# Gated units ahead of projection and transform in the short input's first mixer, with loads in order of use

## The edit

The phase `start` keeps only the norm of tile 0. The gated units come first: tiles 1, 2 and 3 are squared, rooted and applied in unit 0; folding the weights (`wf_do`) moves behind units 6 and 7 (`WFDO`); the projections of the first half stand behind units 7 and 8, those of the second half behind units 9 to 12 with their folds; the transform products move from units 11 to 16 to units 14 to 16, twelve of the 16 at the very end. The squares of tiles 4 to 7 stand in units 6 to 8. SyncE loads tile 0 and the first weight piece, waits for the tile, and goes on tile by tile, each group of loads behind a wait for the one before; the folding weights come after tile 3, into buffers of their own (`WFF`) and no longer through the ring of staging buffers. The tables move from ScalarE's queue to SyncE's and get two semaphores, so that DVE's cast of `wsT` no longer waits for the later group (the convolution tables and the mask). The first output projection waits for DVE and ACT only ahead of the inner products that read what they wrote. The diff, without the declarations of the semaphores and `NWF`, the count of folding pieces in the staging ring, which falls from 3 to 0:

```diff
@@ -262,6 +262,8 @@
     FU, FV, FG0, FG2 = G_[0:4], G_[4:8], G_[8:12], G_[12:16]
     FEO = [HR[:, (4 + i) * WH:(4 + i) * WH + 1024].bitcast(F32) for i in range(4)]
     FE, FO = FEO[0:2], FEO[2:4]
+    WFF = [XTB[:, 0:1024], XTB[:, 1024:2048]] + \
+          [HR[:, 4 * WH + i * 2048:4 * WH + (i + 1) * 2048].bitcast(F32) for i in range(2)]
     TF = [[WFS[:, i * 512:(i + 1) * 512] for i in range(8)], WFP]
     WLA = [WSR[:, 0:1408].bitcast(BF16)] + [HR[:, i * 2816:(i + 1) * 2816] for i in range(3)]
     m_, e_ = outs("s", "fin", 1)
@@ -347,11 +349,12 @@
         return r0, r1, max(min(r, 128 - r) for r in range(r0, r1))
 
     ROUND = [(0,), (1,), (2,), (3,), (4, 6), (5, 7)]
-    SQUARE = {1: 3, 3: 4, 4: 6, 5: 5, 6: 7}
-    ROOT = {1: 3, 4: 4, 6: 5}
-    APPLY = {1: 3, 4: 4, 5: 6, 6: 5, 7: 7}
-    PROJ = {3: (6, 7), 6: (8, 12), 7: (9, 13), 8: (10, 14), 9: (11, 15)}
-    FOLD = {6: 0, 7: 1, 8: 2, 9: 3}
+    SQUARE = {6: (4,), 7: (6, 5), 8: (7,)}
+    APPLY = {0: (1, 2, 3), 7: (4, 6), 8: (5, 7)}
+    SUMS = {0: (1, 2), 1: (3,), 7: (4, 6), 8: (5, 7)}
+    WFDO = {6: range(0, 4), 7: range(4, 8)}
+    PROJ = {7: (0, 1, 2, 3), 8: (4, 5, 6, 7), 9: (8, 12), 10: (9, 13), 11: (10, 14), 12: (11, 15)}
+    FOLD = {9: 0, 10: 1, 11: 2, 12: 3}
 
     def rounds(t):
 
@@ -365,7 +368,7 @@
 
     def dft_tasks(u):
 
-        return {11: (0, 1), 12: (2, 3), 13: (4, 5), 14: (6, 7), 15: (8,), 16: range(9, 16)}.get(u, ())
+        return {14: (0, 1), 15: (2, 3), 16: range(4, 16)}.get(u, ())
 
     def units(ph):
         if ph.kind == "lin" or ph.kind == "mc":
@@ -624,23 +627,33 @@
         for pi, ph in enumerate(phases):
             if ph.kind == "start":
                 x_tile("p", 0, 0)
-                for g_ in range(NWF):
-                    eng.dma_start(out=WST[g_], in_=wfT_d[g_]).then_inc(*stage_in[g_].tick(g_))
-                eng.dma_start(out=SCRF[:, 0:1024], in_=wfT_d[3]).then_inc(*wft_in.tick("all"))
-                x_tile("p", 0, 1)
-                x_tile("p", 0, 2)
-                for i in range(3):
-                    stage_piece()
-                x_tile("p", 0, 3)
                 stage_piece()
-                x_tile("p", 1, 0)
-                stage_piece()
-                x_tile("p", 1, 2)
+                q.wait_ge(x_in[0], ("p", 0))
                 stage_piece()
                 stage_piece()
+                x_tile("p", 0, 1)
+                stage_piece()
+                q.wait_ge(x_in[1], ("p", 1))
+                x_tile("p", 0, 2)
+                for dst, src in ((gainbc[:, :], gainbc_d[:, :]), (bsbc[:, :], bsbc_d[:, :]),
+                                 (SCRF[:, 2560:3072], wsT_d[:, :]), (CDt[:, :], CD_d[:, :]), (W1[:, :], W1_d[:, :]),
+                                 (sgn[:, :], sgn_d[:, :])):
+                    eng.dma_start(out=dst, in_=src).then_inc(*const_in.tick("all"))
+                q.wait_ge(x_in[2], ("p", 2))
+                x_tile("p", 0, 3)
+                for i in range(4):
+                    stage_piece()
+                q.wait_ge(x_in[3], ("p", 3))
+                for i in range(4):
+                    eng.dma_start(out=WFF[i], in_=wfT_d[i]).then_inc(*wft_in[i // 2].tick("all"))
+                q.wait_ge(wft_in[0], "all")
+                x_tile("p", 1, 0)
+                x_tile("p", 1, 2)
                 x_tile("p", 1, 1)
                 x_tile("p", 1, 3)
-                stage_piece()
+                for dst, src in ((ccw[:, :], ccw_d[:, :]), (ccb[:, :], ccb_d[:, :]), (fcw[:, :], fcw_d[:, :]),
+                                 (fcb[:, :], fcb_d[:, :]), (maskt[:, :], maskd[:, 0, :])):
+                    eng.dma_start(out=dst, in_=src).then_inc(*const2_in.tick("all"))
             elif ph.kind == "ab":
                 ng = len(chunk_groups(ph.slab, ph.half))
                 if ph.slab == "s":
@@ -874,27 +887,11 @@
         for pi, ph in enumerate(phases):
             kind, slab = ph.kind, ph.slab
             if kind == "start":
-                for dst, src in ((gvec[:, :], gvec_d[:, :]), (CDt[:, :], CD_d[:, :])):
-                    eng.dma_start(out=dst, in_=src).then_inc(*g_in.tick("all"))
+                eng.dma_start(out=gvec[:, :], in_=gvec_d[:, :]).then_inc(*g_in.tick("all"))
                 eng.activation(out=RS[0][:, 0:1], in_=epsT[:, 0:1], func=AF.Ln).then_inc(*act_done.tick())
                 start_square(q, eng, 0)
-                for dst, src in ((gainbc[:, :], gainbc_d[:, :]), (bsbc[:, :], bsbc_d[:, :]),
-                                 (SCRF[:, 2560:3072], wsT_d[:, :]), (W1[:, :], W1_d[:, :]), (sgn[:, :], sgn_d[:, :])):
-                    eng.dma_start(out=dst, in_=src).then_inc(*const_in.tick("all"))
                 q.wait_own(act_done)
                 start_root(q, eng, 0)
-                for ct in range(8):
-                    b, n = plan.get(("bank", "wf", ct), (0, 0))
-                    q.wait_ge(pe_done, ("wf", ct))
-                    eng.copy(out=WFP[ct], in_=bank(b)).then_inc(*act_done.tick(("wfp", ct)))
-                for t in (1, 2):
-                    start_square(q, eng, t)
-                    start_root(q, eng, t)
-                    proj_evac(q, eng, 2 * t - 2)
-                    proj_evac(q, eng, 2 * t - 1)
-                for dst, src in ((ccw[:, :], ccw_d[:, :]), (ccb[:, :], ccb_d[:, :]), (fcw[:, :], fcw_d[:, :]),
-                                 (fcb[:, :], fcb_d[:, :]), (maskt[:, :], maskd[:, 0, :])):
-                    eng.dma_start(out=dst, in_=src).then_inc(*const_in.tick("all"))
             elif kind == "ab":
                 if slab == "s":
                     q.wait_ge(dve_done, ("end", pi - 1))
@@ -905,12 +902,9 @@
                         roll_root(pi, t)
                 for u in range(len(todo)):
                     if pi == 1:
-                        for i in {0: (4, 5), 4: (6, 7)}.get(u, ()):
-                            proj_evac(q, eng, i)
-                        if u in SQUARE:
-                            start_square(q, eng, SQUARE[u])
                         if u == 11:
                             q.wait_ge(const_in, "all")
+                            q.wait_ge(const2_in, "all")
                     norm_head(pi, u)
                     h = side(ph, u - 1)
                     if h is not None and h % 2 == 0:
@@ -938,8 +932,21 @@
                                    func=AF.Gelu_apprx_tanh).then_inc(*act_done.tick(("free", b, n)))
                     act_done.name(("uu", pi, u))
                     norm_tail(pi, u)
-                    if pi == 1 and u in ROOT:
-                        start_root(q, eng, ROOT[u])
+                    if pi == 1 and u == 0:
+                        for t in (1, 2, 3):
+                            start_square(q, eng, t)
+                            start_root(q, eng, t)
+                    if pi == 1:
+                        for ct in WFDO.get(u, ()):
+                            q.wait_ge(pe_done, ("wf", ct))
+                            eng.copy(out=WFP[ct], in_=bank(plan.get(("bank", "wf", ct), (0, 0))[0])).then_inc(
+                                *act_done.tick(("wfp", ct)))
+                        for t in SQUARE.get(u, ()):
+                            start_square(q, eng, t)
+                            if t >= 6:
+                                start_root(q, eng, t - 2)
+                            for i in {6: (0, 1, 2, 3), 7: (4, 5, 6, 7)}.get(t, ()):
+                                proj_evac(q, eng, i)
                     for k in dft_tasks(u) if pi == 1 else ():
                         if DFT_BY[k] == "act":
                             dft_evac(q, eng, act_done, k)
@@ -1230,17 +1237,6 @@
             if kind == "start":
                 q.wait_ge(g_in, "all")
                 first_apply(0)
-                for ct in range(8):
-                    b, n = plan.get(("bank", "wf", ct), (0, 0))
-                    q.wait_ge(act_done, ("wfp", ct))
-                    eng.tensor_scalar(out=WFS[:, ct * 512:(ct + 1) * 512], in0=bank(b), scalar1=gvec[:, ct:ct + 1],
-                                      scalar2=None, op0=ALU.mult).then_inc(*dve_done.tick(("free", b, n)))
-                dve_done.name("wfs")
-                first_apply(1)
-                first_apply(2)
-                q.wait_ge(const_in, "all")
-                eng.tensor_copy(out=wsT[:, :], in_=SCRF[:, 2560:3072]).then_inc(*dve_done.tick("wsT"))
-                q.wait_own(dve_done)
             elif kind == "ab":
                 todo = gated(ph)
                 nu = len(todo)
@@ -1274,6 +1270,12 @@
                                           in_=SQV[:, 0:ns * 128].rearrange("p (s d) -> p s d", d=128),
                                           axis=mybir.AxisListType.X, op=ALU.add).then_inc(
                             *dve_done.tick(("vred", pi, u)))
+                    if pi == 1 and u == 0:
+                        for t in APPLY[0]:
+                            first_apply(t)
+                        q.wait_ge(const_in, "all")
```

(62 more changed lines are left out.)

## The program it belongs to

```python
D_MODEL = 1024; BATCH = 8; SEQ = 2048; DEPTH = 2; DEC_BATCH = 1; DEC_SEQ = 16384
CHUNK = 128; D_A = 512; D_B = 512; D_C = 1024; D_FF = 2816

def mixer_ab(h, w_in, sgu_gain, w_s, b_s, w_out):
    p = h @ w_in
    u = jax.nn.gelu(p[..., :D_A]); v = jax.nn.gelu(p[..., D_A:2 * D_A]); f = p[..., 2 * D_A:]
    v = rmsnorm(v.reshape(Bn, S, A_HEADS, A_HEAD_DIM), sgu_gain)
    vc = v.reshape(Bn, S // CHUNK, CHUNK, A_HEADS, A_HEAD_DIM)
    s = jnp.einsum('hpq,bnqhd->bnphd', w_s, vc) + jnp.transpose(b_s)[None, None, :, :, None]
    a = u * s.reshape(Bn, S, D_A)                      # gated half
    fr = f.reshape(Bn, S, B_GROUPS, B_GROUP_DIM).astype(jnp.float32)
    ff = jnp.fft.fftn(fr, axes=(1, 3), norm='ortho').real.astype(h.dtype).reshape(Bn, S, D_B)
    return jnp.concatenate([a, ff], axis=-1) @ w_out   # Fourier half beside it

def trunk(x, ...):                # the same weights for both inputs
    for l in range(DEPTH):
        h = rmsnorm(x, norm_mix[l])
        x = x + (mixer_ab(h, ...) if l % 2 == 0 else mixer_c(h, ...))   # mixer_c: gated width-3 convolution
        h = rmsnorm(x, norm_ffn[l])
        x = x + conv_ffn(h, ...)  # up-projection, width-3 convolution, silu gate, down-projection
    return rmsnorm(x, final_norm)

def reference(x_prompt, x_sample, ...):   # (8, 2048, 1024) and (1, 16384, 1024)
    return trunk(x_prompt, ...), trunk(x_sample, ...)
```

## Baseline

| | before |
|---|---|
| median of 3 runs | 2995.29 us (2985.6 to 3003.39) |
| profiled execution | 3010.74 us |
| its span, slowest core (core 4) | 3009.2 us |
| spans of the eight cores | 2959.8 to 3009.2 us |
| PE busy, share of the span | 2865.0 us, 95% |
| DVE busy | 1855.4 us, 62% |
| ACT busy | 1567.8 us, 52% |
| POOL busy | 1056.3 us, 35% |
| moved by DMA | 486.90 MB, mean 162 GB/s |

### Profiler output for the unedited kernel

One profiled execution on the slowest core, in us unless ns is written; L12 is line 12 of the kernel. 1 busy time (PEld: TensorE's weight loads), 2 busy tenths in 40 slices (PEclk: granted clock), 3 DMA queues, 4 the chain that ended last, 5 costly groups with the idle time before them and its releaser, 6 DMA issues.

```text
span 3009.2 us, 62265 instructions; the slowest of 8 cores (2959.8 to 3009.2 us)
## 1 busy us (share of the span) xinstructions
PE 2865.0 (95%) x20608; PEld 1917.0 (64%) x20608; DVE 1855.4 (62%) x3727; ACT 1567.8 (52%) x2753; POOL 1056.3 (35%) x1380
## 2 busy tenths in 40 slices
PE   4888999999999989999999899999999999999998
PEld 3654666666666656666667776666666666666666
DVE  3744775585366667547635448856854657864973
ACT  3435664687345667547643425634641334653762
POOL 1554666565544467632211212312310001320321
PEclk9998889999999999999999999999999999999999
DMA  7267889657777689969976522222222212222332
GB/s 217 78 192 208 238 230 292 207 176 210 243 236 226 184 234 283 275 235 272 298 253 162 174 72 89 75 81 69 73 85 74 71 64 75 78 80 72 105 131 57
DMA packets 189562, 486.90 MB, mean 162 GB/s; under 512 B 21440, under 2 KB 67904, under 8 KB 188736
## 3 DMA queue, kind: packets, MB, share of 16 engines
q1 hardware_dynamic: 187520, 481.85, 53.0%
q10 hardware_dynamic: 1728, 1.07, 0.1%
HBM read 374.85 MB, written 108.00 MB: 160 GB/s over the span
## 4 chain that ended last, share of the span: by engine, by line
PE 78%; DMA 6%; DVE 5%; ACT 4%; issue 4%; POOL 2%; SPq 1%; ACTq 0%; DVEq 0%; POOLq 0%
PE PS L1896 37%; PE PS L1868 22%; PE PS L1920 8%; DMA XTB<-xtok_s 3%; PE PS L1942 2%; PE PS L1587 2%; PE PS L1606 1%; DMA P_s<-ZOB 1%; PE PS L1791 1%; DVE SCRF L1375 1%; PE PS L1803 1%; ACT SCRF L1005 1%; ACT ZOB L790 1%; PE PS L1712 1%; DVE BR L1188 1%
## 5 line engine op out<-in xcount | busy, mean ns | idle before, releaser
L1896 PE MATMUL PS<-HR,WBF 128*128 128x344 bf16 (+3 forms) x8448 | 1286.3, 314 | 13.7 <-DVE SCRF L1346 12.2
L1346 DVE SCALAR_TENSOR_TENSOR SCRF<-PS,fcw_t,SCRF 128x342 f32<-128x342 f32 (+3 forms) x2112 | 1073.1, 567 | 276.9 <-ACT SCRF L1005 275.2
L1896 PEld LDWEIGHTS PS<-HR,WBF 128*128 128x128 bf16 x8448 | 827.0, 98 | 455.2 <-issue 20.7
L1548 POOL TENSOR_TENSOR BR<-SCRF 128x341 bf16<-128x341 f32 (+2 forms) x528 | 439.1, 834 | 1258.6 <-ACT SCRF L990 1234.2
L1005 ACT ACTIVATE SCRF<-PS,fcb_t,fcw_t 128x342 f32<-128x342 f32 (+3 forms) x1056 | 614.3, 634 | 433.3 <-PE PS L1896 366.9
L1868 PE MATMUL PS<-BR,WBF 128*128 128x342 bf16 (+3 forms) x5040 | 757.2, 309 | 9.2 <-POOL WBF L1442 4.0
L1868 PEld LDWEIGHTS PS<-BR,WBF 128*128 128x128 bf16 x5040 | 492.1, 98 | 260.6 <-issue 12.2
L1320 DVE TENSOR_TENSOR XR<-PS,XR 128x342 f32<-128x342 f32 (+2 forms) x360 | 178.9, 511 | 509.6 <-PE PS L1868 509.5
L1920 PE MATMUL PS<-HR,WBF 128*128 128x343 bf16 (+4 forms) x2304 | 343.1, 308 | 8.2 <-DVE BR L1381 8.2
L1920 PEld LDWEIGHTS PS<-HR,WBF 128*128 128x128 bf16 x2304 | 222.4, 97 | 127.7 <-issue 13.5
L990 ACT ACTIVATE SCRF<-SCRF 128x341 f32<-128x341 f32 (+2 forms) x528 | 256.9, 487 | 25.4 <-DVE SCRF L1346 22.9
(11 more groups left out here) (151 smaller groups left out, 1936.0 us busy)
## 6 DMA issues: line engine op xcount, KB each, us to landing
WBF<-wd_up SPq DMA_DIRECT2D x132, 512.0 KB, 3.9
XTB<-xtok_s SPq DMA_DIRECT2D x128, 512.0 KB, 6.6
WSR<-up_w SPq DMA_DIRECT2D x88, 512.0 KB, 6.7
Z_s<-ZOB SPq DMA_DIRECT2D x128, 256.0 KB, 5.9
WBF<-wd_dn SPq DMA_DIRECT2D x44, 704.0 KB, 4.5
wd_up<-WBF SPq DMA_DIRECT2D x44, 512.0 KB, 7.7
WBF<-wd_mc SPq DMA_DIRECT2D x24, 768.0 KB, 4.5
WSR<-dn_w SPq DMA_DIRECT2D x32, 512.0 KB, 7.8
```

The costliest lines, as they stand in the source:

```text
L1346: eng.scalar_tensor_tensor(out=dst[:, 0:n_], in0=PS[:, b * 512 + tap:b * 512 + tap + n_], scalar=fw[:, tap, j:j + 1], in1=dst[:, 0:n_], op ...
L1548: eng.tensor_tensor(out=BIG[:, i, t0 - o0:t1 - o0], in0=SG[u % 2][:, 0:n_], in1=CV[u % 3][:, 0:n_], op=ALU.mult).then_inc(*pool_done.tick( ...
L1896: m = eng.matmul(bank(b, hn), lhsT=wb[:, hf * 1024 + c * 128:hf * 1024 + (c + 1) * 128], rhs=H[:, c, t0 - 1 - hb:t1 + 1 - hb], start=(c == ...
```

## Timing with the edit

About level: a run takes 0.45% less time than it did.

The changed kernel takes 2982.53 us (median of 18 runs, 2969.83 at the lowest), beside 2997.43 us for the kernel before on the same chip (18 runs). The ratio, like every count, median and mean of executions further down, leaves out the executions in which one or both groups of four cores (0 to 3, 4 to 7) ran far slower at a lower clock, 3 of the 18 before and 6 of the 18 after; the medians of the rest are 2990.6 and 2979.0 us. The ratio is 0.9955, with a 95% interval from 0.9935 to 0.9975, which is some 13 us.

A forecast was written before the change was run, and what follows sets the result against it. TensorE was taken as busiest in the first 186 us, with 49 us idle; only idle time could go. Terms 5 + 6 + 10 + 3 + 2 - 5 - 2 - 1 = 18 us gave 2977 us, range 2960 to 2993 us.

The forecast's parts named there:

- The first tile: Start of the chain: input tile 0, loaded with one weight piece, should land some 5 us earlier, a gain of 5 us.
- tiles 1 to 3: Square, sums, root and applies in a row inside unit 0: TensorE waits about 5 us longer, a loss of 5 us.
- the mask table: Its 9.3 us wait leaves the path, minus what other work hid: a gain of 6 us.
- The second, the clock: TensorE's granted clock in the first 186 us, 0.92 and 0.95 in the middle stretches: a gain of 3 us.
- Between 60 and 140 us: More work ready later, behind the units, where DVE trails in the kernel before: a gain of 10 us.
- The second half's tiles: Work for these tiles between units 8 and 9: a loss of 2 us.
- The output projection's later waits: The output projection, behind the transform, waits later for what it reads: 2 us returned.
- The transform at the end: The transform needs its tables one behind the other: a loss of 1 us.
- the outcome that had been given the smaller chance of the two: Whole kernel's time within 0.5% of before, chance 0.33, against 0.60 for faster by over 0.5%.

## Looking back

### Why the prediction was right in its direction and its range, and too high in its sum

The measured gain of some 13 us has two parts, about half and half. The first, 5 to 8 us, belongs to the change, and its main cause is that TensorE waits less in the second half of the mixer phase: behind 113 us it stood idle for 9.5 us in the kernel before and for 2.5 us in the changed one, most of it in waits for DVE. The second is not shown to belong to the change: the kernel before had a pair of cores at a granted clock of 0.81 for some 163 us in its profile, and 7 of its 15 executions beside the result took 2995 to 3013 us, where none of the changed kernel's 12 took more than 2984.2 us. That these 7 had such a pair, too, is argued from their times and was seen in the profiled execution alone.

**What the change itself gives: 5 to 8 us.** Where executions with such a stretch are left out, the changed kernel took 2984.3 us and the kernel before 2989.3 us beside it on one chip; on another, on which all executions had short pieces of it, 2993.7 and 3001.6 us. On the chip of the result the 8 quicker executions of the kernel before have a median of 2985.3 us and the changed kernel's 12 one of 2979.0 us. The output projection, the first work behind the phase, starts at 181.7, 179.0 and 179.9 us in three profiles of the changed kernel (means of the cores, 180.2 us together), and at 184.4 us in the profile before. TensorE's idle time up to that point fell from 48.9 to 43.4 us, and its busy time rose by 1.3 us, which makes up the 4.2 us; 0.8 us of them comes back right behind this point, in a wait inside the output projection's first products. By stretch (means over the eight cores, before and the three profiles after together): 32.5 and 32.1 us idle up to 57 us, 3.8 and 2.6 us up to 82 us, 3.0 and 6.1 us up to 113 us, 9.5 and 2.5 us behind 113 us. So all of the gain, and more, lies behind 113 us. There the waits for DVE's scaling of v ahead of the spatial product fell from 4.7 to 2.0 us, those for applies from 2.7 to 0.1 us, and the gap between the last transform product and the output projection from 1.7 us to nothing. The kernel before has applies of the second half's tiles, folds and gated units on DVE together there. Its chain of waits (core 4) is all DVE at this place; the chain of the changed kernel (core 6) is all TensorE:

```profile
115.92 4.18 DVE BR L1188 x8
120.10 0.61 DVE HR L1203
120.87 0.61 issue
121.48 0.69 DVE HR L1203
123.38 0.68 DVE vstat L1273
124.05 2.41 DVE XNB L1257 x4
```
```profile
118.26 3.45 PE PS L1647 x16
121.71 1.75 PE PS L1793 x16
123.46 1.75 PE PS L1805 x16
125.43 3.45 PE PS L1647 x16
```

That the separation of applies and folds closes these waits is read from the two chains; no run isolated it. One execution alone does not show so small a gain at its end: in the two profiled ones the six cores of the kernel before that never fell to 0.81 ended at 2968.7 us as a mean, at a mean clock of 0.990, and the eight of the changed kernel at 2973.6 us, at 0.988. Over several executions the mean of all cores was 6.3 us lower on one chip and 6.2 us lower on another.

**The first tile and tiles 1 to 3: 5 us won and 5 us lost, as forecast.** The prediction put 5 us on the first tile landing earlier and took 5 us off for tiles 1 to 3, normed in a row inside the first unit. The first tile did land 4.5 us earlier (10.4 against 14.9 us, medians of the cores), TensorE's first product came 4.3 us earlier, and the first unit 35 us earlier; TensorE's idle time up to 57 us stayed at 32 us. The kernel before had filled that time with folding weights and projections; the changed kernel fills it with units, and they wait in turn. On its profiled core TensorE waits, behind its first product, 6.3 us for root and apply of the first tile, 2.8 us for POOL's cast of the weights of u, 8.1 us for the squares of tiles 1 to 3, and 5.7 us for DVE, which is busy with the applies of tile 3. Tile 3 lands at 42.1 us where it had landed at 38.1 us, and its norm comes after that. The loads were not the only limit: with the waits between them taken out, tile 3 landed at 37.1 us and the output projection started at 178.4 us, 1.8 us earlier, because the chain went over to square, sums, root and apply of one tile after the other; the time without stretches at 0.81 was 2979.1 us, on another chip.

**The first step that failed, the mask table: 6 us forecast, nothing measured.** The prediction took a wait of 9.3 us out of the chain and counted two thirds of it. In the kernel before with this part of the change alone, unit 3's products started 15.5 us behind those of unit 0, against 15.6 us without it, the output projection started no earlier (186.2 against 184.7 us), and the ratio of the times was 1.003 (0.9999 to 1.0062). Root and apply of tile 3 end last there, whether the mask is waited for or not.

**The second, the clock: 3 us forecast as a gain, measured as a loss of about 2 us.** Up to the output projection the cores spent 14.9 us at 1.2 GHz before, as a mean, and 22.2, 20.5 and 22.6 us after. Of this 12.8 us fell in TensorE's busy time before and 16.9 us after, and a microsecond at half the clock costs half of one. The largest part of the difference lies between 82 and 113 us, where the kernel before lost nothing by the clock and the changed one has drops behind its waits for the norm of the second half's tiles. The kernel before first (core 4), then the changed one (core 6), with the granted clock as the third number from the end:

```profile
82.00:113.00 31.00, 28.28 (x224) 20.94 (x222) 22.01 (x52) 21.15 (x25) 9.76 (x11) 1.00 0.26 95
```
```profile
82.00:113.00 31.00, 22.82 (x131) 12.56 (x129) 17.47 (x44) 20.24 (x27) 5.22 (x6) 0.94 0.37 136
```

**Between 60 and 140 us: 8 us forecast, 3.6 us measured.** The prediction counted 10 us for more ready work behind the units and took off 2 us for the second half's tiles. Idle time from 60 to 140 us fell from 12.3 to 8.7 us. The second half's tiles are the mis-sized term: from 82 to 113 us it rose by 3.1 us, because tiles 4 to 7 are normed in units 6 to 8; on the profiled core TensorE stood idle three times there, for 2.5, 2.8 and 2.9 us. Normed one unit earlier they left it idle for 2.4 us instead of 6.1 us in this stretch, as a mean of the cores, 2 us of waiting came back ahead of it, and the output projection started at 177.0 us. The kernel then took 2973.8 us, 12 us less than the kernel before on the same chip; the changed kernel itself has 2979.0 us, on another chip.

**The small terms.** The output projection's later waits were to return 2 us. In the 10 us behind the last transform product TensorE stood idle for 1.8 us before and for 0.8 us after, on every core, so 1.0 us came. The transform at the end was to cost 1 us through its tables, and its last twelve products ran with no gap from 162 to 184 us on the profiled core, and with gaps of at most 1.8 us together on the others; idle time from 140 us to the end of the transform was 2.3 us before and 2.4 us after.

**What held, and what was luck.** The direction and the range, 2960 to 2993 us, held. The forecast of 2977 us is near the measured 2982.53 us by luck, though: 18 us of work were expected and 5 to 8 us came, and the rest of the 13 us is, as far as the times tell, the clock of the kernel before. By the ratio the gain is 0.45%, which is within 0.5%, the outcome that had been given the smaller chance of the two.

**The other half: pairs of cores at 0.81.** Of 30 executions of the kernel before on one chip, 10 had a pair of neighbouring cores at a low mean clock, at a median of 3003.2 us against 2985.7 us without; on a second chip 1 of 18 had it, on a third all had it in short pieces. Of the kernel before's own 15 executions beside the result, 7 lie between 2995.3 and 3012.6 us and 8 between 2980.8 and 2990.6 us; the changed kernel's 12 all lie under 2984.2 us. The Trainium skill, in the page "TensorE: Matmul & The Clock Gate", Part 1, tells of a peak-current limiter that takes a die to 13/16 of the clock once three of its cores run dense products, and holds it there while the load lasts. The level agrees with the 0.81 of these rows; the extent does not: in the profile before only cores 4 and 5 of their die had it, and from 436 to 600 us core 4 was granted its full clock again while TensorE was busy for 162.5 of 164 us. The measurement decides here.

Whether the order of loads and units changes how often a pair falls into it stays open. For it speaks that 0 of 12 beside 7 of 15 on the first chip would be a rare chance (about 1 in 140 if the executions are independent and the 7 had it). Against it speaks that the changed kernel had it in 1 of 8 executions on the second chip, where the kernel before had it in 1 of 18, and that two variants of the changed kernel had it in 4 of 16 on the chip where the kernel before had it in 13 of 39: 3 of 8 without the waits between the loads, 1 of 8 with the second half's norm one unit earlier. And the kernel before on the first chip gave no clocks core by core except in its profiled execution.

### What to carry to other kernels

Count the idle time of the limiting engine by stretch, before and after, and not the start of its first useful work: work that starts 35 us earlier wins nothing if what it waits for next is as far away. A wait that ends a chain is worth only its distance to the next wait behind it, and two experiments here, on the wait for the mask and on the waits between the loads, found that distance to be nothing and some 2 us. When the slowest of eight cores is the measure, look at every core's clock before a difference under 1% is put down to the change, and repeat it on another chip.

### What the runs showed of the hardware

A granted clock of 0.81 came to both cores of a neighbouring pair (2 and 3, 4 and 5, 6 and 7) together and in the profiles never to one of them alone; counted from each core's own start, its beginnings lie 0.2 us apart in most pairs and 4 us in one. In three profiles it began at 266 to 273 us, where the first up projection of the short input begins, and lasted about 163 us; the up projection took 191 to 194 us on the marked cores and 165 to 170 us on the others, so a pair lost about 24 us by it; in a fourth it came to one pair in short pieces from 32 us and in long ones from 56 us, and at 2853 us to another; on a third chip it came in pieces of 4 to 15 us between 289 and 1437 us. Three chips differed in how often: 13 of 39 executions of the kernel before, 1 of 18, and 15 of 15.
